# Gates of a state-space branch taken out of its scan, for two of four tiles

## The chip, the core and the metric

The kernel runs on one core of one Trainium2 chip. A core has five engines that run side by side, each through its own list of instructions in order: TensorE (PE in the profile: matrix products into PSUM banks), VectorE (DVE), ScalarE (ACT: functions of single elements), GpSimd (POOL: here it only issues indirect DMAs, the gathers of expert rows) and SyncE (SP: it issues the loads of weights). They wait for each other by semaphores. The metric is the time of one execution on the device in microseconds, lower is better.

## The reference, cut to what matters

Two blocks over 512 tokens of width 1024, all in float32. The change touches the first block's state-space branch:

```
def ssd_branch(z, xs, bs, cs, dt, valid, ...):
    xbc = silu(causal_dwconv(concat([xs, bs, cs]), conv_w) + conv_b) * valid
    ...
    y = ssd_chunked_scan(...)                 # 8 groups of 256 channels, state carried from chunk to chunk
    y = y + xh * d_skip
    y = group_rmsnorm(y * silu(z), norm_g, SSD_N_GROUPS)   # norm over each group's 256 channels
    return y @ w_out

proj = u @ w_in[l]        # z (2048 columns), xs, bs, cs, dt, sb, sc, sx, gates are its parts
merged = g[..., :D_MODEL] * y_ssd + g[..., D_MODEL:] * y_sc      # g = sigmoid(gates)
h = h + merged @ w_o[l]
ff = peer_ffn(u2, w_q, sub_keys, expert_u, expert_v)  # 8 heads x 16 experts a token: 128 rows of
                                                      # expert_u (dot products) and of expert_v (sum)
```

z is a product of the normed input with 2048 columns of w_in. Nothing in the scan needs it: it enters when y is done, and only the norm of y reads the result.

## The kernel before

The 512 tokens are four tiles of 128. Work is cut into small units, each with a share on one or more engines. Generators in Python yield them (`plan_scan`, `plan_sum`, `plan_choose`, `plan_experts`, the second block's `plan_attend` and `plan_feed`), `merge` interleaves two of them by their estimated cost, and `make_plan` joins all into one list. Every engine then walks through this list and issues its own part of each unit, so the list is the order on all engines. Each engine's branch for a unit stands in `tensor`, `vector`, `scalar`, `sync` and `gpsimd` in `build`.

The stages, in the order of the list:
- the scan of tile 0 (`plan_scan`, q = 0), its sum (`plan_sum`, q = 0: norm of y, transposes of y, products with the gate and output weights, sum into h),
- the choice of tile 0's experts (`plan_choose`) merged with the scan of tiles 1 to 3 (q = 1). The scan runs over 8 groups. Step g of it makes the products of group g (xs, bs, cs; then z; then the short convolution of column block g-1) and walks group g-1 through its three chunks: `back`, `cb`, `outer`, `y`, `state`,
- the sum of tile 1, then the choice of tile 1's experts (stages `query` and `top`), merged with the sum of tiles 2 and 3 (stages `late` 2 and `sum` 2) from the first quarter of the indices on; then the choice for tiles 2 and 3, and the second block.

All along, the experts' units are dealt in: `dot` (one of 128 dot products of a tile, VectorE, with a gathered row of 4 KB per token, 512 KB in all), `vrow` or `rows` (the weighted sum). `QUOTA` says for each stage, cut into equal parts by estimated cost, how many of them each part gets. `PIECES` cuts tile 1's choice into four quarters, and the gathers of a quarter may start when its indices (`chosen`, VectorE) are written. Gathered rows lie in a ring of 11, later 16, buffers; a gather is issued when the instruction that used its buffer is done.

z before the change: in step g, `zprod` half 0 multiplies tiles 1 and 2 (16 matmuls of 256 columns on TensorE), half 1 tile 3 (8 matmuls), with one load of 1024 KB ("wg", q, g, 2). ScalarE takes the Silu (`zkeep`), VectorE multiplies y by it in `state` (three multiplications of 128x256 a group), and ScalarE squares it for the norm (`yss`). The norm of y for tiles 2 and 3 (`ynorm` 2, in two parts: seven groups, then the last) stands in tile 1's sum, behind the merges of column blocks 2 and 4. In the sum of tiles 2 and 3 the transposes of y (`yturn`, 8 units of 4) come first; ScalarE copies them out, and the 8 column blocks follow: gate products (16 matmuls of 256 columns), products of y and of the short convolution (24), and on VectorE `merged`. The first gate product stands still earlier. `wo` multiplies the merged result by w_o and VectorE adds it to h.

Weights go through four buffers `wr`, shared by all these loads and filled in the order of the list; a load waits until the product that used its buffer last is done.

## Time and profile before

| | us |
|---|---|
| median of three runs | 2537.29 (2533.53 to 2545.41) |
| the profiled execution, in all | 2533.14 |
| its span in the trace | 2531.3 |
| TensorE busy | 2151.6 |
| VectorE busy | 1501.0 |
| GpSimd busy (it issues the gathers) | 1016.5 |
| ScalarE busy | 650.4 |

The views of the trace all count from the start of the span. The busy time by stretch tells how full each engine is, the granted clock of TensorE as a share of 2.4 GHz, and how busy the 16 DMA engines are. The order of time lists one engine's instructions and, in brackets, its idle time before one of them and what ended it. The chain of waits follows the last instruction back to what released it, step by step. A matmul in float32 leaves two records in the trace and a transpose one; the counts in the order of a program (below) are matmuls.

### The profile page before, as it was taken

The page shows a single profiled execution, that of the slowest core. Times are in us where ns is not written, and L with a number is a line of the kernel's source. Part 1 is how long each engine was busy: PE and PEld are TensorE (multiplying, and loading weights), DVE is VectorE, ACT ScalarE, POOL GpSimd, SP SyncE. Part 2 cuts the span into 40 slices and gives each one's busy share as a digit, 9 for nine tenths or more (in the row PEclk, how much of TensorE's full clock was granted, in tenths as well). Part 3 has the DMA queues.
Part 4 walks back from the last instruction along what each step waited for, and adds up shares of the span by engine and source line. Part 5 has one row for each costly group of instructions (what it writes and reads, how often), then busy time and mean ns, then how long its engine had stood idle before and what let it go on. Part 6 is the DMA issues. An engine that isn't in the chain of part 4 may idle for free.

```text
span 2531.3 us, 29184 instructions
## 1 busy us (share of the span) xinstructions
PE 2151.6 (85%) x10726; PEld 1515.9 (60%) x10726; DVE 1501.0 (59%) x3509; ACT 650.4 (26%) x1832; POOL 1016.5 (40%) x1028
## 2 busy tenths in 40 slices
PE   8999998999999998796775367376879799999998
PEld 7999785666666977674531255221265555545695
DVE  3441179999999458657445576810067755787321
ACT  6672235566555121001100101110022000001220
POOL 0000014555665204435466554666644544673000
PEclk9999999999998998898897678578887899999999
DMA  7776568999999969989899888999978998999585
GB/s 254 243 236 239 201 258 299 402 401 393 377 380 340 370 246 379 386 329 406 332 406 367 299 337 326 386 338 366 408 307 324 411 354 306 412 411 370 181 317 172
DMA packets 196750, 839.81 MB, mean 332 GB/s; under 512 B 22000, under 2 KB 22384, under 8 KB 164864
## 3 DMA queue, kind: packets, MB, share of 16 engines
q0 software_dynamic: 147456, 536.94, 55.0%
q1 hardware_dynamic: 43808, 290.72, 30.7%
q10 hardware_dynamic: 5344, 10.29, 1.3%
q8 instruction: 85, 1.39, 0.2%
q14 instruction: 57, 0.47, 0.1%
HBM read 835.70 MB, written 2.16 MB: 331 GB/s over the span
## 4 chain that ended last, share of the span: by engine, by line
PE 57%; DVE 20%; issue 9%; POOL 5%; ACT 5%; DMA 2%; another core or an unknown queue 1%; ACTq 0%; DVEq 0%
PE ps L1171 56%; DVE rows L2699 10%; POOL rows L1143 5%; DMA rows<-in_pv,eidxT 1%; DVE arena L2251 1%; DMA wr<-in_wgate 1%; DVE ps L2723 1%; DVE h L2723 1%; ACT arena L1694 1%; DVE rows L2165 0%; DVE arena L2313 0%; ACT L1831 0%; DVE rows L2163 0%; ACT arena L1825 0%
## 5 line engine op out<-in xcount | busy, mean ns | idle before, releaser
L1143 POOL DMA_INDIRECT rows<-in_pu,eidx x512 | 483.9, 945 | 918.5 <-DVE arena L2251 362.9
L1171 PE MATMUL ps<-arena,wr 128*128 128x128 f32 (+4 forms) x3968 | 778.5, 355 | 36.2 <-issue 24.1
L1171 PEld LDWEIGHTS ps<-arena,wr 128*128 128x128 f32 x3968 | 608.4, 195 | 184.2 <-issue 43.0
L2699 DVE CUSTOM_DVE_ANT_0 rows<-rows,ps 128x1024 f32<-128x1024 f32 x512 | 593.9, 1216 | 10.8 <-issue 5.6
L1171 PE MATMUL ps<-hT,wr 128*128 128x128 f32 (+2 forms) x1600 | 370.9, 390 | 49.4 <-issue 45.6
L1143 POOL DMA_INDIRECT rows<-in_pv,eidx x256 | 288.8, 1128 | 208.9 <-DVE h L2723 103.7
L1171 PEld LDWEIGHTS ps<-hT,wr 128*128 128x128 f32 x1600 | 262.7, 199 | 154.7 <-issue 63.6
L1143 POOL DMA_INDIRECT rows<-in_pv,eidxT x256 | 243.7, 952 | 158.9 <-issue 69.7
L1171 PE MATMUL ps<-rows,wz 128*32 128x512 f32 x1024 | 178.0, 761 | 86.6 <-DMA rows<-in_pv,eidxT 61.9
L1171 PE MATMUL ps<-wr,arena 128*128 128x256 f32 (+2 forms) x704 | 182.5, 415 | 1.6 <-ACT arena L1903 1.5
L2723 DVE SCALAR_TENSOR_TENSOR h<-rows,wgt,h 128x1024 f32<-128x1024 f32 x132 | 169.0, 1280 | 6.6 <-DMA rows<-in_pv,eidx 4.6
L2723 DVE SCALAR_TENSOR_TENSOR ps<-rows,wgt,ps 128x1024 f32<-128x1024 f32 x122 | 156.6, 1284 | 7.2 <-DMA rows<-in_pv,eidx 5.9
L1171 PEld LDWEIGHTS ps<-wr,arena 128*128 128x128 f32 x704 | 130.7, 194 | 48.8 <-issue 32.8
L1171 PEld LDWEIGHTS ps<-rows,wz 128*32 128x32 f32 x1024 | 38.5, 127 | 199.9 <-issue 197.5
L1171 PE MATMUL ps<-wr,fT 128*128 128x512 f32 x304 | 132.3, 593 | 2.2 <-issue 2.0
L2251 DVE SCALAR_TENSOR_TENSOR arena<-arena,vec 128x144 f32<-128x144 f32 (+2 forms) x160 | 74.8, 467 | 50.1 <-ACT arena L1754 43.0
L2355 DVE TENSOR_TENSOR arena<-arena,ps 128x256 f32<-128x256 f32 (+1 forms) x24 | 12.2, 509 | 152.2 <-PE ps L1171 152.2
L1171 PEld LDWEIGHTS ps<-wr,fT 128*128 128x128 f32 x304 | 57.5, 190 | 75.0 <-issue 75.0
L2000 ACT ACTIVATE fT<-ps 128x384 f32<-128x384 f32 (+1 forms) x44 | 16.9, 384 | 277.1 <-PE ps L1171 148.5
L2635 DVE TENSOR_TENSOR fT<-fT,ps 128x384 f32<-128x384 f32 (+1 forms) x44 | 18.5, 421 | 112.8 <-PE ps L1171 92.4
L1171 PE MATMUL ps<-arena 128*128 128x64 f32 (+3 forms) x352 | 66.0, 319 | 11.0 <-DVE arena L2310 6.4
L2621 DVE TENSOR_TENSOR h<-h,ps 128x512 f32<-128x512 f32 x8 | 5.5, 687 | 110.4 <-remote 88.3
(405 smaller groups left out, 2260.1 us busy)
## 6 DMA issues: line engine op xcount, KB each, us to landing
wr<-in_wg SPq DMA_DIRECT2D x48, 1024.0 KB
wr<-in_wgu SPq DMA_DIRECT2D x33, 1024.0 KB
wr<-in_wgate SPq DMA_DIRECT2D x24, 1024.0 KB
wr<-in_wso SPq DMA_DIRECT2D x24, 1024.0 KB
wr<-in_wq SPq DMA_DIRECT2D x16, 1152.0 KB
wr<-in_wsc SPq DMA_DIRECT2D x16, 1024.0 KB
wr<-in_wqku SPq DMA_DIRECT2D x15, 1024.0 KB
wr<-in_wdn SPq DMA_DIRECT2D x14, 1024.0 KB
```

What stands on the lines that cost most here:

```text
L1143: e.indirect_dma_start(ring[slot_of[i]], None, A[table], bass.IndirectOffsetOnAxis(ap=index[:, t, k:k + 1], axis=0)).then_inc(gathered[slo ...
L1171: return e.matmul(o, l, r, start=start, stop=stop, skip_group_check=True)
L1694: e.activation(dst[:, kk, col:col + w_], b[:, 128 * k:128 * k + w_], ACT.Copy, scale=gv[:, kk:kk + 1]).then_inc(*act.up("turn", tag, s, half))
L2000: e.activation(FD[t0]["fT"][:, j, :], b[:, 0:nr], ACT.Silu).then_inc(*act.up("silu", t0, j))
L2251: e.scalar_tensor_tensor(out=tx[:, c1:n] if k < 3 else xg[:, s_, c1:n], in0=x[:, k + c1:k + n], scalar=W["convw"][:, q4 + k:q4 + k + 1], i ...
L2355: e.tensor_tensor(flat, flat, b[:, 0:2 * nr], MUL).then_inc(*dve.up("mg", q, j))
L2621: e.tensor_tensor(hv, hv, b[:], ADD).then_inc(*dve.up("wout", t0, hf, t))
L2635: e.tensor_tensor(fT[:, j, :], fT[:, j, :], b[:, 0:nr], MUL).then_inc(*dve.up("fT", t0, j))
L2699: e.tensor_tensor_reduce(row, row, wide[:], 1.0, 0.0, MUL, ADD, dots[:, k:k + 1]).then_inc(*dve.up(*u))
L2723: e.scalar_tensor_tensor(out=sum_, in0=row, scalar=wgt[:, k:k + 1], in1=sum_, op0=MUL, op1=ADD).then_inc(*dve.up(*u))
```

## The change

`GATED = (1, 1)` says that only the first tile of each scan gets its gate inside it: tile 0 and tile 1. For tiles 2 and 3, z is left out of the scan, and a new loop at the head of their sum does it, group by group: a load of the same weights ("wzl"), the product `zlate` (16 matmuls), the Silu into the space that holds the transposed y later (two halves, used in turn), one multiplication of 128x512 on VectorE (`zmul`), two squares on ScalarE (`zsq`). Multiplication and squares run one and two groups behind the product. The norm of y of tiles 2 and 3 stands behind the loop and no longer in tile 1's sum. Of `QUOTA` only the parts of stage ("sum", 2) are new.

```diff
+GATED = (1, 1)
-('sum', 2): (4, 10, 2, 11, 13, 14, 0, 27)
+('sum', 2): (12, 18, 10, 11, 13, 5, 0, 12)
...
-            pl.add("zprod", q, g, half, p=min(2, nt - 2 * half) * mmc(256))
+            pl.add("zprod", q, g, half, p=min(2, GATED[q] - 2 * half) * mmc(256))
...
-        return [unit(s_) for s_ in range(4)] + [zunit(half) for half in range((nt + 1) // 2)]
+        return [unit(s_) for s_ in range(4)] + [zunit(half) for half in range((GATED[q] + 1) // 2)]
...
     if q == 2:
         yield "gated"
+        for g in range(G + 2):
+            if g < G:
+                pl.load(("wzl", g), A["wg"][g, 2], 2048, ("pe", "zlate", g))
+                pl.take(("zlate", g), "lo", ("act", "zlate", g))
+                pl.add("zlate", g, p=nt * mmc(256))
+                yield True
+            if 0 <= g - 1 < G:
+                pl.add("zmul", g - 1, v=vc(512))
+                yield True
+            if g > 1:
+                pl.add("zsq", g - 2)
+        for part in range(2):
+            pl.add("ynorm", 2, part, v=2 * vc((1792, 256)[part]))
+            yield True
     for i in range(4 * nt):
         pl.take(("yturn", q, i), "lo", ("act", "yturn", q, i))
...
-        if q == 1 and j in (2, 4):
-            pl.add("ynorm", 2, j // 4, v=2 * vc((1792, 256)[j // 4]))
...
+                elif kind == "zlate":
+                    g = u[1]
+                    w.wait_ge(*pe.at("wo", 1, 1, 1, 0))
+                    w.wait_ge(*pe.at(*u))
+                    if g > 1:
+                        w.wait_ge(*dve.at("zmul", g - 2))
+                    e.activation(zlate_of(g), bank[pl.bank[u][0]][:], ACT.Silu).then_inc(*act.up(*u))
...
+                elif kind == "zmul":
+                    g = u[1]
+                    yv = M[1]["yh"][:, g, 256:768]
+                    w.wait_ge(*act.at("zlate", g))
+                    w.wait_ge(*dve.at("yin", 1, g, 2))
+                    e.tensor_tensor(yv, yv, zlate_of(g), MUL).then_inc(*dve.up(*u))
...
                 elif kind == "ynorm":
-                    w.wait_ge(*act.at("yss", scan_of(q), 7 if part else 6))
+                    w.wait_ge(*act.at(*(("zsq",) if q == 2 else ("yss", q)), 7 if part else 6))
```

How the order moves, at three places. In these rows ps is PSUM, wr the weights, `128x256 x16` sixteen matmuls of 256 columns. First, TensorE in a group of the scan of tiles 1 to 3; the rows `ps<-wr,arena 128x256` are z. Before:

```order
L1171 MATMUL ps<-arena,wr 128x384 x8
L1337 MATMUL ps<-con,eidxT 128x128 x2
L1171 MATMUL ps<-arena 128x64 x4
L1171 MATMUL ps<-st,rows 128x256
L1171 MATMUL ps<-wr,arena 128x256 x16
L1309 MATMUL ps<-con,rows 128x128 x3
L1171 MATMUL ps<-rows 128x128
L1171 MATMUL ps<-wr,arena 128x256 x8
L1171 MATMUL ps<-arena 128x256
L1171 MATMUL ps<-arena,wr 128x384 x8
L1337 MATMUL ps<-con,eidxT 128x128 x2
```

and now:

```order
L1189 MATMUL ps<-arena,wr 128x384 x8
L1365 MATMUL ps<-con,eidxT 128x128 x2
L1189 MATMUL ps<-arena 128x64 x4
L1189 MATMUL ps<-st,rows 128x256
L1189 MATMUL ps<-wr,arena 128x256 x8
L1337 MATMUL ps<-con,rows 128x128 x3
L1189 MATMUL ps<-arena,wr 128x384 x8
L1189 MATMUL ps<-rows 128x128
L1189 MATMUL ps<-arena 128x256
L1189 MATMUL ps<-arena,wr 128x384 x8
L1365 MATMUL ps<-con,eidxT 128x128 x2
```

The second z product is gone and the first is halved: 8 matmuls a group where 24 stood. The count of `dot` and `vrow` units ahead of each group's last `state` is the same within one.

Second, TensorE in the choice of tile 1. `ps<-rows,wr 128x128 x16` is a query product, `ps<-wr,rows` the scores, `ps<-con,arena` (L1360, later L1388) a transpose of y, `ps<-con,vec` the row for the first dot products. Before:

```order
L1171 MATMUL ps<-con,vec 128x128 x8
L1360 MATMUL ps<-con,arena 128x128 x8
L1171 MATMUL ps<-rows,wr 128x128 x16
L1360 MATMUL ps<-con,arena 128x128 x4
L1171 MATMUL ps<-wr,rows 128x128 x2
L1360 MATMUL ps<-con,arena 128x128 x8
L1171 MATMUL ps<-rows,wr 128x128 x16
L1360 MATMUL ps<-con,arena 128x128 x8
L1171 MATMUL ps<-wr,rows 128x128 x2
L1360 MATMUL ps<-con,arena 128x128 x4
L1171 MATMUL ps<-arena,wr 128x256 x8
```

and now, from the same place:

```order
L1189 MATMUL ps<-con,vec 128x128 x8
L1189 MATMUL ps<-wr,arena 128x256 x16
L1189 MATMUL ps<-rows,wr 128x128 x16
L1189 MATMUL ps<-wr,rows 128x128 x2
L1189 MATMUL ps<-wr,arena 128x256 x16
L1189 MATMUL ps<-rows,wr 128x128 x16
L1189 MATMUL ps<-wr,rows 128x128 x2
L1189 MATMUL ps<-wr,arena 128x256 x16
L1189 MATMUL ps<-rows,wr 128x128 x16
L1189 MATMUL ps<-wr,rows 128x128 x2
L1189 MATMUL ps<-wr,arena 128x256 x16
L1189 MATMUL ps<-rows,wr 128x128 x16
```

and further on, to the end of the sum of tiles 2 and 3:

```order
L1189 MATMUL ps<-wr,rows 128x128 x2
L1189 MATMUL ps<-wr,arena 128x256 x48
L1388 MATMUL ps<-con,arena 128x128 x32
L1189 MATMUL ps<-arena,wr 128x256 x176
L1452 MATMUL ps<-con,xf 128x128
L1189 MATMUL ps<-arena,wr 128x256 x128
L1189 MATMUL ps<-wr,arena 128x512 x32
```

The transposes of y stood between the queries; now z stands there, 128 matmuls in all, and the 32 transposes and the 304 matmuls of the sum stand behind all of it.

Third, VectorE at the end of the choice of tile 1; `ISA rows,dots` is a dot product, L2355 and L2357 a merge. Before, from the last quarter of the indices (`eidx`) on:

```order
L2456 TENSOR_SCALAR eidx<-junk 128x32
L2461 TENSOR_REDUCE rows<-gate 128x8
L2463 RECIPROCAL rows<-rows 128x8
L2465 TENSOR_TENSOR gate<-gate,rows 128x128
L2355 TENSOR_TENSOR arena<-arena,ps 128x512
L2357 TENSOR_TENSOR arena<-arena 128x256
L2699 ISA rows,dots<-rows,ps 128x1024
L2699 ISA dots 128x1
L2699 ISA rows,dots<-rows,ps 128x1024
L2699 ISA dots 128x1
L2355 TENSOR_TENSOR arena<-arena,ps 128x512
L2357 TENSOR_TENSOR arena<-arena 128x256
```

and now, some rows behind the same place (L2385 is the multiplication by z, L2396 the large products of the norm):

```order
L2751 ISA rows,dots<-rows,ps 128x1024
L2751 ISA dots 128x1
L2385 TENSOR_TENSOR arena<-arena 128x512 x2
L2141 TENSOR_SCALAR held<-held 128x2x7
L2148 RECIPROCAL held<-held 128x2x7
L2150 TENSOR_TENSOR held<-held 128x2x7
L2152 TENSOR_TENSOR held<-held 128x2x7
L2154 TENSOR_SCALAR held<-held 128x2x7
L2156 TENSOR_TENSOR held<-held 128x2x7
L2396 TENSOR_TENSOR arena<-arena,held 128x7x256 x2
L2751 ISA rows,dots<-rows,ps 128x1024
L2751 ISA dots 128x1
```

Two column blocks had been merged when the last indices were written, now none has. Between the first and the last quarter of tile 1's indices VectorE had 31 dot products and has 11; from there to the choice of tiles 2 and 3 it had 66 and has 87.

## Rows read from the trace of the kernel before

**Rows 1.** The page: span, busy time by engine, chain of waits.

```profile
span 2531.3 us, 29184 instructions
...
PE 2151.6 (85%) x10726; PEld 1515.9 (60%) x10726; DVE 1501.0 (59%) x3509; ACT 650.4 (26%) x1832; POOL 1016.5 (40%) x1028
...
PE 57%; DVE 20%; issue 9%; POOL 5%; ACT 5%; DMA 2%; another core or an unknown queue 1%; ACTq 0%; DVEq 0%
```

**Rows 2.** Busy us by stretch (granted clock, DMA share, GB/s at the end).

```profile
core 0: us, PE busy (x) PEld busy (x) DVE busy (x) ACT busy (x) POOL busy (x), PEclk, DMA share, GB/s
400.00:800.00 400.00, 384.75 (x1525) 264.68 (x1524) 382.25 (x614) 234.00 (x669) 229.91 (x220) 0.99 1.00 385
941.30:1029.40 88.10, 73.14 (x374) 64.10 (x371) 76.86 (x284) 12.62 (x26) 40.10 (x42) 0.90 0.96 374
1029.60:1131.70 102.10, 85.97 (x372) 72.58 (x373) 52.48 (x96) 4.75 (x8) 41.61 (x45) 0.92 0.93 358
1131.70:1165.40 33.70, 26.66 (x63) 11.48 (x61) 30.30 (x54) 1.15 (x2) 21.36 (x23) 0.97 0.97 375
```

**Rows 3.** TensorE in order of time, group 0's z: start, us, what, records (two a matmul).

```profile
354.15 7.07 PE L1171 MATMUL ps<-wr,arena 128*128 128x256 f32 x32
...
365.52 3.62 PE L1171 MATMUL ps<-wr,arena 128*128 128x256 f32 x16
```

**Rows 4.** Groups by shape, 400 to 800 us: count, busy us, mean ns, idle before.

```profile
L2313 DVE TENSOR_TENSOR arena<-arena 128x512 f32<-128x512 f32 x14 | 9.7, 694 | 3.2 <-ACT arena L1831 2.1
...
L2333 DVE TENSOR_TENSOR arena<-arena,rows 128x256 f32<-128x256 f32 x21 | 8.9, 426 | 0.7
...
L1858 ACT ACTIVATE junk<-arena 128x256 f32<-128x256 f32 x21 | 8.8, 417 | 105.2 <-DVE arena L2333 89.0 <-DVE arena L2330 15.7 <-ACT arena L1784 0.6
...
L1773 ACT ACTIVATE rows<-ps 128x512 f32<-128x512 f32 x7 | 4.2, 597 | 0.1
...
L1858 ACT ACTIVATION_READ_ACCUMULATOR junk<-arena 128x1 f32 x21 | 3.9, 187 | 0.0
```

**Rows 5.** VectorE in order of time, norm of y of tiles 2 and 3.

```profile
844.14 0.42 DVE L2355 TENSOR_TENSOR arena<-arena,ps 128x256 f32<-128x256 f32 x1 [5.90 <-PE ps L1171]
...
844.92 0.17 DVE L2097 TENSOR_SCALAR held<-xf 128x14 f32<-128x14 f32 x1
845.37 0.24 DVE L2104 RECIPROCAL held<-held 128x14 f32<-128x14 f32 x1 [0.28 <-ACT held L1638]
...
846.48 3.96 DVE L2344 TENSOR_TENSOR arena<-arena,held 128x1792 f32<-128x1792 f32 x2
850.36 1.28 DVE L2723 SCALAR_TENSOR_TENSOR h<-rows,wgt,h 128x1024 f32<-128x1024 f32 x1
...
866.03 0.76 DVE L2344 TENSOR_TENSOR arena<-arena,held 128x256 f32<-128x256 f32 x2
```

**Rows 6.** Groups by shape, 290 to 400 us: the maxima of tile 0's choice.

```profile
L2163 DVE MAX8 arena<-arena 128x8 f32<-128x128 f32 x32 | 7.7, 282 | 22.2 <-ACT arena L1911 21.9
```

**Rows 7.** TensorE in order of time; the last two rows: chain of waits, 936 to 972.

```profile
935.93 1.04 PE L1360 MATMUL ps<-con,arena 128*128 128x128 f32 x8
936.80 3.74 PE L1171 MATMUL ps<-rows,wr 128*128 128x128 f32 x32
...
940.81 0.61 PE L1171 MATMUL ps<-wr,rows 128*128 128x128 f32 x4
...
956.00 1.11 PE L1360 MATMUL ps<-con,arena 128*128 128x128 f32 x4 [8.55 <-issue]
...
1130.73 27.63 PE L1171 MATMUL ps<-wr,arena 128*128 128x512 f32 x64
...
946.57 7.93 DMA rows<-in_pu,eidx
...
966.70 0.18 DVE junk L2405
```

**Rows 8.** The same columns for the dot products alone (two instructions each).

```profile
941.30:1029.40 88.10, 36.65 (x62) 0.90 0.96 374
```

**Rows 9.** ScalarE in order of time; last, one line's durations in ns (min/median/max).

```profile
845.13 0.21 ACT L1638 ACTIVATE held<-held 128x14 f32<-128x14 f32 x1 [16.53 <-DVE held L2097]
...
858.77 1.28 ACT L1634 ACT_TABLE_LOAD   x1
860.07 0.20 ACT L1634 ACTIVATE sm<-sm 128x1 f32<-128x1 f32 x1
...
L1879 ACT ACTIVATE arena<-ps,vec x16: 465/474/512, 936.6 to 964.9; 128x256 f32<-128x256 f32 x16
```

**Rows 10.** VectorE in order of time: first quarter of indices, two merges, last sum.

```profile
941.15 0.18 DVE L2456 TENSOR_SCALAR eidx<-junk 128x32 uint32<-128x32 f32 x1
...
1033.58 0.68 DVE L2355 TENSOR_TENSOR arena<-arena,ps 128x512 f32<-128x512 f32 x1
...
1131.00 0.69 DVE L2355 TENSOR_TENSOR arena<-arena,ps 128x512 f32<-128x512 f32 x1 [16.12 <-PE ps L1171]
...
1164.72 0.68 DVE L2365 TENSOR_TENSOR h<-h,ps 128x512 f32<-128x512 f32 x1
```

**Rows 11.** Busy us in stretches of 10 us, columns as in rows 2.

```profile
950.00:960.00 10.00, 4.00 (x12) 3.34 (x13) 8.47 (x30) 1.22 (x3) 7.50 (x8) 0.59 1.02 411
960.00:970.00 10.00, 9.73 (x56) 8.63 (x55) 6.50 (x33) 3.62 (x7) 1.30 (x2) 0.90 0.92 370
1050.00:1060.00 10.00, 2.30 (x5) 0.96 (x5) 7.85 (x14) 0.00 (x0) 7.51 (x9) 0.71 1.02 409
1060.00:1070.00 10.00, 5.46 (x12) 3.80 (x13) 0.00 (x0) 0.60 (x1) 1.85 (x2) 0.50 1.03 410
```

More of the change, by code:

```diff
@@ L328, in across @@
                 yield True
[L329 to L330 removed]
+            pl.add("state", q, g, c, v=vc(256) * (1 if k is None else 3 if k < GATED[q] else 2))
+            if k is not None and k < GATED[q]:
                 yield True
```

40 lines of the change are left out of this document (29 added, 11 removed).

## The prediction

> **What bounds the kernel now.** I read the head of the page first. The profiled execution has a span of 2531.3 us and 2533.1 us in all. TensorE is busy for 85% of it, and the chain of waits lies 57% on TensorE and 20% on VectorE [rows 1]. This average hides two different places, so I went to the busy time by stretch [rows 2]. In 400 to 800 us, the scan of tiles 1 to 3, TensorE is busy for 384.75 of 400 us, VectorE for 382.25, and the DMA share is 1.00. Three resources are full at once, and relief of one of them shows up only as far as the other two allow. From 941.3 us (the first quarter of tile 1's expert indices) to 1165.4 us (the last sum into h for tiles 2 and 3) TensorE is busy for 73.14 + 85.97 + 26.66 = 185.8 of 224.1 us. That second stretch has 38.3 us of TensorE idle, and the first has 15.
>
> So the question has two terms: A, what the scan gives back without the gates; B, what they cost where they now stand.
>
> **What moves.** One group's gates z for two tiles are 16 matmuls, 7.07 us [rows 3]. Eight groups make 56.6 us of TensorE. They leave the scan and come back between tile 1's query products. Nothing of TensorE's work disappears. The weights of z are loaded in the scan as before, for tile 1, and once more behind it: 8 loads of 1024 KB, 8.4 MB of new traffic. The multiplications by z shrink in number: 16 of 128x256 at 0.426 us (6.8 us) leave the scan [rows 4], and 8 of 128x512 at 0.694 us, the price of the nearest row of that shape [rows 4], come behind it. The 16 squares on ScalarE (0.42 + 0.19 us each [rows 4]) move too; ScalarE is busy for 234 of 400 us in the scan [rows 2] and I cost that at nothing. The norm of y of tiles 2 and 3 leaves tile 1's sum. There it took 5.4 us of VectorE in the larger part [rows 5], inside a stretch in which VectorE waits for TensorE (5.90 us just before it), so its departure gives nothing.
>
> **Term A, what comes back.** The order shows the same count of expert instructions ahead of each group's last state in the scan, within one, before and after; so the gathers of each group stay and so does VectorE's load, less 6.8 us.
> Group 0: its z products of tiles 2 and 3 stand on TensorE ahead of the last scores of tile 0's choice, 7.1 us in all [rows 3]. VectorE's first maxima wait 21.9 us there for scores copied by ScalarE [rows 6], so TensorE is what it waits for. I take 5 of the 7.1 us, since the last scores are not the whole wait.
> Groups 1 to 7: TensorE gets 49.5 us of slack, but VectorE is then the bound. It gives its 6.8 us of multiplications, and I add a quarter of its 17.7 idle us (400 less 382.25), 4 us, for waits that end with TensorE.
> A = 5 + 6.8 + 4 = 16 us. The upper bound has all of VectorE's idle time gone: 7.1 + 6.8 + 17.7 = 31.6. The lower bound is 0: the DMA share is already 1.00, and the same bytes must pass.
>
> **Term B, what the new place costs.** I follow TensorE from 941.3 us, in the order of the changed kernel.
> (a) The z products now begin where the transposes of y stand, at 935.9 us [rows 7], and alternate with queries 4 to 7. That is 56.6 + 4 x 3.74 + 5 scores x 0.61 = 74.7 us, of which 5.4 fall before 941.3. The idle 8.55 us behind the burst of first gathers stays (the chain has a gather's 7.93 us there [rows 7]). The last z product ends at 69.3 + 8.55 = 77.9 us after the mark. VectorE is ready earlier: of its 76.86 busy us up to the fourth quarter of the indices 36.65 are 31 dot products [rows 2, 8]; 11 remain, so some 23 us fall away there and 4 multiplications (2.8 us) come. Two queues carry the new steps here. On ScalarE the Silu of group g waits for VectorE's product of group g-2, and behind it stand the copies of queries and scores that TensorE and VectorE need. The first such product stands behind the second decoding, which begins at 966.7 us now [rows 7]; group 2's z leaves TensorE at 966 to 974 us by the sum above. The two meet, so I cost it at nothing; if that cover fails, each late product costs its delay once. On SyncE's queue the loads of z stand between those of the queries and wait for the same four buffers; one takes 1.05 MB / 374 GB/s = 2.8 us alone, inside a product of 7.07 us and a query of 3.74.
> (b) Now a wait with nothing beside it. The norm needs the last group's z: Silu 0.60 [rows 4], product 0.69, two squares 1.2, then the table load for the square root 1.28 + 0.20, the root 0.21, and VectorE from its reciprocal to the end of both large products 5.0 [rows 5, 9]. 9.2 us. The transposes of y need that norm, and everything that stands behind them on TensorE queues with them: the next gate product has its weights but stands later in the order. Before, that norm lay in tile 1's sum, and its parts had ended at 850.4 and 866.8 us [rows 5].
> (c) The transposes then go at the pace of ScalarE's 16 copies at 0.474 us [rows 9]: 7.6 us.
> (d) 304 matmuls of 256 columns at 7.07 / 16 us are 134.4 us. In the trace the merges of one column block follow each other in (1131.00 - 1033.58) / 5 = 19.5 us [rows 10] (both ends of the stretch are rows there too), not in 40 x 0.442 = 17.7: contention and a slow clock are in it. For six whole blocks that adds 10.8. 145.2 us.
> (e) The last product, 27.63 us [rows 7], and the sum into h, 0.68 us [rows 10]: 28.3 us. Before, 27 dot products stood between the last merge and the next choice, and VectorE was busy for 30.30 of the last 33.7 us [rows 2]; the new deal leaves 12 there, so TensorE sets the end.
> Sum: 77.9 + 9.2 + 7.6 + 145.2 + 28.3 = 268.2 us against 224.1. B = +44 us.
> Bounds: with no idle in (a), the transposes at their own 1.04 us per 8 (4.2 us [rows 7]) and (d) at 17.7 a block, it is 245.4 us, +21. With the 8.4 MB paid in full at the stretch's 374 GB/s [rows 2], 22.4 us more, +66.
> Behind this stage tile 1 has had 98 dot products where it had 97, the rest of its experts follows in the same order, and I expect the shift to be carried to the end.
>
> **The rules of the skill that speak here.** First the clock. After that idle 8.55 us the granted clock is 0.59 in 950 to 960 us and 0.90 in the next ten [rows 11]. The lower level is 1.2 GHz against 2.4; 8.2 + 2.0 us were spent at it, worth 5.1 us of lost work. The Trainium skill (TensorE: Matmul & The Clock Gate, section HAM oscillation) says that waits between bursts of matmuls let the clock fall and that the next burst starts slow, each time. By that rule step (b) costs 5.1 us more. It is the fourth case below. Second the table load. The load takes 1.28 us, and the next ScalarE instruction starts 1.30 us after the load's start [rows 9]. The Trainium skill (ScalarE: Activation LUTs, section What ACT_TABLE_LOAD costs) adds a drain of about 1.38 us to each switch; by it (b) would be 1.4 us longer. The row shows no such drain, so I leave it out.
>
> **The forecast and its rivals.** Net is 44 - 16 = +28 us: 2533.1 + 28 = 2561 for an execution like the profiled one. That one is 4.2 us below the median 2537.3, so the forecast for the median is **2565 us**. Chance 0.50.
> Rival 1, faster: TensorE, not VectorE, sets the scan's pace. For it: 96% busy there, and a chain that is mostly TensorE's. Against it: VectorE is 95.6% busy in the same stretch. All 56.6 us come back: 2537.3 - 56.6 + 44 = 2525 us, and with B at its lower bound 2502. It decides from A = 44 us on, 5.5 us in each of eight groups, and 7.1 us are to be had in each. Chance 0.15.
> Rival 2, about the same: the 38.3 us of idle in the second stretch take the work in, B = +21, and A = 16 stays: 2542 us. For it: in 1050 to 1070 us TensorE is busy for only 7.8 us [rows 11]. Against it: the wait (b) is new, and the sum's blocks cannot start before it. Chance 0.15.
> Rival 3, dearer: the second load of the weights is a transfer that nothing hides, since gathers fill the DMA queues to 0.93 to 0.97 [rows 2]. B = +66: 2587 us. Chance 0.12.
> Rival 4, the clock falls in the new wait and the transposes and first gate products run at half speed: 2570 us. Chance 0.08.
> That the change does not do what it says can be left out: the order shows 8 instead of 24 matmuls of z in a group of the scan, and 128 of them behind it.
>
> **How the numbers follow.** Both bounds of both terms give 2537.3 + 21 - 31.6 = 2527 and 2537.3 + 66 = 2603; rival 1 lies at 2525. The range is 2520 to 2600. 0.5% is 12.7 us, about what a measurement can tell from no change. Slower than that are the forecast and rivals 3 and 4, less the part of the forecast near its lower edge: 0.67. Within it is rival 2 with that part: 0.18. Faster: 0.15.
>
> **What would show it.** A: the time from the first dot product of tile 0 to the last multiplication of the scan shortens by about 11 us, and VectorE's busy share there rises above 97%. B: from the first quarter of tile 1's indices to the last sum into h of tiles 2 and 3, about 268 us instead of 224; a gap of some 9 us on TensorE ahead of 32 transposes; blocks of the sum at 18 to 20 us. The forecast is wrong if the scan shortens by 40 us or more, if that gap is covered, or if the time behind 1165 us, which I take as unchanged, shrinks because more gathers have landed.

## The result and the profile after

The changed kernel has a median of 2566.89 us (2547.59 to 2583.0, 20 runs) beside 2536.51 us for the kernel before in the same comparison: a ratio of 1.0121, 95% interval 1.0102 to 1.0139, so 30 us slower. 2565 was forecast. The profiled execution took 2575.5 us, 9 us above the median.

The page of the changed kernel, the lines that answer to [rows 1]:

```profile
span 2573.7 us, 29167 instructions
...
PE 2155.4 (84%) x10726; PEld 1520.6 (59%) x10726; DVE 1500.5 (58%) x3501; ACT 636.4 (25%) x1818; POOL 1024.9 (40%) x1028
...
PE 56%; DVE 22%; issue 9%; ACT 4%; another core or an unknown queue 3%; POOL 3%; DMA 1%; DVEq 0%; ACTq 0%; SPq 0%
```

TensorE is busy for 3.8 us more than before and VectorE for 0.5 less; nearly all of the 42.4 us of added span is idle time on both, so it has to be looked for by place. This table holds the start of marked VectorE instructions in the traces (us). "After again" is a second profiled execution of the changed kernel, told of below.

| mark | before | after | after again |
|---|---|---|---|
| first merge of tile 0's sum | 218.4 | 220.0 | 220.1 |
| first dot product of tile 0 | 389.7 | 389.4 | 387.3 |
| first merge of tile 1's sum | 832.2 | 830.3 | 827.1 |
| first quarter of tile 1's indices | 941.2 | 938.3 | 935.1 |
| fourth quarter of them | 1029.4 | 1014.1 | 1009.3 |
| last merge of the sum of tiles 2, 3 | 1131.0 | 1179.3 | 1174.9 |
| last sum into h, tiles 2, 3 | 1164.7 | 1206.7 | 1202.3 |
| last dot product of tile 1 | 1224.7 | 1262.0 | 1258.2 |
| end | 2531.3 | 2573.7 | 2553.3 |

From the first dot product to the first merge of tile 1 the changed kernel takes 440.9 us where it was 442.5. From the first quarter of the indices to the last sum it takes 268.4 where it was 223.6, or 269.1 where it was 224.2 with that sum's own time. From there to the end it is 1367.0 against 1366.6, but 1351.0 in the second trace.

Busy us by stretch in the changed kernel (busy us and records of PE, PEld, DVE, ACT and POOL, then granted clock, DMA share, GB/s). The first line answers to the first of [rows 2]; the others cover the new stage and what follows it:

```profile
400.00:800.00 400.00, 357.29 (x1309) 230.15 (x1309) 384.65 (x612) 213.32 (x628) 239.51 (x223) 0.94 1.00 390
...
938.30:1014.20 75.90, 65.15 (x360) 58.61 (x359) 55.62 (x246) 12.64 (x33) 21.10 (x22) 0.91 0.81 304
1014.30:1179.40 165.10, 146.99 (x664) 127.32 (x664) 103.64 (x190) 22.19 (x51) 76.38 (x81) 0.93 0.96 373
1179.40:1207.40 28.00, 27.28 (x64) 11.78 (x62) 14.05 (x25) 1.15 (x2) 8.30 (x9) 1.00 0.87 333
1207.40:1262.00 54.60, 31.14 (x136) 26.66 (x136) 40.39 (x88) 9.49 (x24) 27.97 (x31) 0.80 0.86 330
```

In the scan TensorE has 27.5 us less to do in these 400 us, VectorE is as full as before (384.65 against 382.25), and the DMA share is still 1.00. TensorE gained idle time there that nobody uses, and its granted clock fell from 0.99 to 0.94.

TensorE of the changed kernel in order of time (start, us, engine, line, operation, tiles, records; idle before and what ended it):

```profile
933.08 7.07 PE L1189 MATMUL ps<-wr,arena 128*128 128x256 f32 x32
939.99 3.73 PE L1189 MATMUL ps<-rows,wr 128*128 128x128 f32 x32
...
962.68 5.97 PE L1189 MATMUL ps<-rows,wr 128*128 128x128 f32 x32 [7.74 <-DMA wr<-in_wq]
...
998.14 20.89 PE L1189 MATMUL ps<-wr,arena 128*128 128x256 f32 x96
1030.58 1.94 PE L1388 MATMUL ps<-con,arena 128*128 128x128 f32 x8 [11.56 <-DVE arena L2396]
1032.80 6.06 PE L1388 MATMUL ps<-con,arena 128*128 128x128 f32 x24 [0.28 <-issue]
1038.65 41.70 PE L1189 MATMUL ps<-arena,wr 128*128 128x256 f32 x192
```

The first line is z of group 0, the line of 96 records z of groups 5 to 7. Then comes the new wait of 11.56 us for the norm (L2396), the transposes in 8.1 us, and the sum's blocks, without a gap for 47 us (four short pauses of 6.0 us in all follow). What the 11.56 us are made of shows on VectorE and ScalarE. VectorE first:

```profile
1014.13 0.23 DVE L2508 TENSOR_SCALAR eidx<-junk 128x32 uint32<-128x32 f32 x1
...
1016.12 0.69 DVE L2385 TENSOR_TENSOR arena<-arena 128x512 f32<-128x512 f32 x1
...
1019.61 1.46 DVE L2385 TENSOR_TENSOR arena<-arena 128x512 f32<-128x512 f32 x2
1023.81 0.17 DVE L2141 TENSOR_SCALAR held<-held 128x14 f32<-128x14 f32 x1 [2.74 <-ACT junk L1902]
1025.37 0.24 DVE L2148 RECIPROCAL held<-held 128x14 f32<-128x14 f32 x1 [1.39 <-ACT held L1666]
...
1026.47 3.96 DVE L2396 TENSOR_TENSOR arena<-arena,held 128x1792 f32<-128x1792 f32 x2
```

and ScalarE:

```profile
1016.88 1.28 ACT L1895 ACT_TABLE_LOAD   x1 [3.65 <-DVE arena L2385]
...
1019.76 0.58 ACT L1895 ACTIVATE arena<-ps 128x512 f32<-128x512 f32 x1
...
1023.20 0.42 ACT L1902 ACTIVATE junk<-arena 128x256 f32<-128x256 f32 x1
1023.53 0.19 ACT L1902 ACTIVATION_READ_ACCUMULATOR junk<-arena 128x1 f32 x1
1023.73 1.28 ACT L1662 ACT_TABLE_LOAD   x1
1025.03 0.20 ACT L1662 ACTIVATE sm<-sm 128x1 f32<-128x1 f32 x1
```

The last z product ends at 1019.03. ScalarE then does a Silu and six more squares, since the squares of two earlier groups still stand behind this Silu in its list, and only then loads the table.

But TensorE is not what this chain starts from. On VectorE four of the eight multiplications by z (L2385) stand behind the last indices (1014.13), with dot products between them. The Silu of group 6 has to wait for the first of these four (3.65 us of idle time on ScalarE, then a table load), and the last Silu starts only when ScalarE has worked off what stands before it. From the last indices to the first transpose it is 16.45 us. It is 16.44 or 16.45 us in eight traces, in the one too where TensorE has hardly any z work (the experiments below). So VectorE's choice of experts sets the start of the transposes here, and TensorE is just behind it.

### The profile page after: what moved, and what is told of

It reads as the page before. It is cut to its first block, busy times and chain, and to the rows that moved or that the text cites. A ratio compares the mean times of both kernels' runs of the same rounds, so it can differ in the third digit from the quotient of the medians.

```text
span 2573.7 us, 29167 instructions
## 1 busy us (share of the span) xinstructions
PE 2155.4 (84%) x10726; PEld 1520.6 (59%) x10726; DVE 1500.5 (58%) x3501; ACT 636.4 (25%) x1818; POOL 1024.9 (40%) x1028
## 4 chain that ended last, share of the span: by engine, by line
PE 56%; DVE 22%; issue 9%; ACT 4%; another core or an unknown queue 3%; POOL 3%; DMA 1%; DVEq 0%; ACTq 0%; SPq 0%
PE ps L1189 55%; DVE rows L2751 8%; POOL rows L1161 3%; DVE arena L2295 1%; DVE arena L2209 1%; DVE h L2775 1%; DVE ps L2775 1%; DVE arena L2207 1%; DVE arena L2211 1%; ACT arena L1722 1%; DVE arena L2357 1%; DVE arena L2488 1%; DVE rows L2295 0%; DVE arena L2321 0%
## 5 line engine op out<-in xcount | busy, mean ns | idle before, releaser
L1189 PE MATMUL ps<-hT,wr 128*128 128x128 f32 (+2 forms) x1600 | 365.1, 388 | 31.7 <-issue 27.9
L1189 PE MATMUL ps<-rows,wz 128*32 128x512 f32 x1024 | 170.1, 754 | 88.5 <-DMA rows<-in_pv,eidxT 61.8
L1189 PEld LDWEIGHTS ps<-arena 128*128 128x128 f32 (+1 forms) x352 | 50.1, 205 | 40.3 <-DVE arena L2354 25.5
```

Of the source, the lines that this page charges most:

```text
L1189: return e.matmul(o, l, r, start=start, stop=stop, skip_group_check=True)
```

## Experiments: does TensorE's relief reach the scan's end?

Two theories of term A. In one, VectorE sets the pace of the scan and TensorE's relief is worth next to nothing. In the other, TensorE's relief comes back. The texts below name two more: TensorE sets the pace, but its lower clock ate the gain (theory P), and the DMA queues set it (theory D). Seven traces in which the changed kernel's scan was left as it is (the kernel itself twice, and five variants edited elsewhere) give 439.6 to 441.0 us for the scan, so differences of a microsecond say nothing.

**The z products back in the scan.** The changed kernel, with the 16 matmuls a group of tiles 2 and 3 computed in the scan too; the results are not used.

```diff
-                    for c in range(2 * half, min(GATED[q], 2 * half + 2)):
-                        o = 256 * (c - 2 * half)
+                    for c in range(2 * half, 3 if q else 1):
+                        o = 256 * min(1, c - 2 * half)
```

> The changed kernel, but in each group of the scan TensorE makes the z products of tiles 2 and 3 as before (24 matmuls instead of 8, the results of 16 unused); everything else, the late products too, stays as changed. Theory V (VectorE sets the scan's pace, TensorE's freed time was never the limit): the time stays that of the changed kernel, about 2567 us within 6, and the stretch from the first dot product of tile 0 to the first merge of tile 1 stays at 441 us. Theory P (TensorE sets it, and its lower granted clock in the lighter scan ate the gain): the lighter scan gained nothing only because the clock fell, so with full load the clock comes back and the time also stays, but then the granted clock in 400 to 800 us must be 0.99 and TensorE's busy time above 380 us with VectorE idle for more than 25. Theory T (TensorE's time does count one for one): 2567 + 50 = 2617 us.

Measured: 2564.02 us, ratio 1.0121 (1.0072 to 1.017), the changed kernel's own. The scan took 444.3 us. Its busy time by stretch:

```profile
400.00:800.00 400.00, 389.30 (x1534) 266.69 (x1532) 381.13 (x608) 214.01 (x628) 235.01 (x220) 0.98 0.99 386
```

TensorE has its 389 busy us back and the clock its 0.98; the time is the same within what is measured. The interval of the ratio leaves room for 12 us either way, so the scan in the trace says more: it is 3.3 to 4.7 us longer than the seven others. That is what TensorE's 49 us are worth there. Theory P asked for over 25 us of idle time on VectorE and this row has 18.9; the tap in the kernel before (below) speaks against it more clearly.

**The multiplications back in the scan.** The changed kernel with 16 unused VectorE multiplications of 128x256 in that scan.

```diff
+                        elif q == 1:
+                            then()
+                            e.tensor_tensor(m[f"zs{g % 2}"][:, k, :], yc, yc, MUL).then_inc(...)
```

> The changed kernel with 16 more multiplications on VectorE in tile 1 to 3's scan, of the size of those taken out (128x256, about 0.43 us each, 6.8 us together), into a buffer nobody reads. If VectorE alone sets this scan the scan goes from about 440 us to 445 to 449 and the time by 5 to 8 us, ratio 1.014 to 1.0155. If waits between the engines take them in, the scan stays at 438 to 443 us, ratio 1.011 to 1.013. The stretch in the trace tells more than the ratio here.

Measured: 2570.44 us, ratio 1.0161 (1.013 to 1.0192). The scan took 444.5 us beside 439.6 to 441.0: 3.5 to 4.9 of the 6.8 us came through, a little less than the 5 to 9 us named. The z products and the multiplications do not add up, though: either alone brings the scan to 444.3 or 444.5 us, and the kernel before, which has both, took 442.5 us, and 441.8 in the trace with the new deal. Why is open.

**One tap of the convolution less on VectorE, in both kernels.** It leaves out one of three taps in the scan of tiles 1 to 3, 19.8 us of VectorE, first in the changed kernel, then in the kernel before; the edit is the same.

```diff
-                    for k in range(1, 4):
+                    for k in (1, 3) if q else range(1, 4):
```

> The changed kernel without one of the three taps that VectorE adds in the scan of tiles 1 to 3 (part of the computation is left out: 32 instructions of 128x384 at 0.62 us, 19.8 us of VectorE). Theory V: the scan shortens by about 18 to 20 us and the time is 2547 to 2550 us. Theory D (the gathers and the weights on the DMA queues set the pace, share 1.00 there): the scan stays at 441 us and the time at 2567, since no byte is saved.

Measured: 2548.66 us, ratio 1.0042 (1.0006 to 1.0079), 18 to 20 us (by median or ratio) below the changed kernel. The scan shrank to 427.8 us, by 12 to 13 of VectorE's 19.8 us and not by 18 to 20; the rest of the gain lies outside it. No byte was saved, so the DMA queues, busy for a share of 1.00, were no bound for these 12 to 13 us.

> The kernel before, without the same tap as in tap_after (part of the computation is left out; 19.8 us of VectorE in the scan of tiles 1 to 3). Theory V (VectorE alone sets the scan's pace, with or without the gates): the same 16 to 18 us come back as in the changed kernel, ratio 0.993 to 0.994. If TensorE, 96% busy there, is a second bound close behind VectorE: less than half of that, ratio above 0.997. That difference is what the change's freed time is worth once VectorE is relieved.

Measured: 2516.45 us, ratio 0.9933 (0.9907 to 0.9959), 17 us below the kernel before. The scan: 429.1 us against 442.5. Here TensorE still has all its z work, and VectorE's relief comes through all the same: TensorE was no close second bound behind it, and it did not set the pace, at whatever clock. The two scans without the tap (427.8 and 429.1 us) are only 1.3 us apart, though one holds the gates of tiles 2 and 3 and the other does not.

**VectorE's load moved to ScalarE, in the kernel before.** The product of x with its decay (`xw`), one instruction of 128x256 a chunk on VectorE, becomes four of ScalarE in the scan of tiles 1 to 3.

```diff
+                            e.activation(m[f"xw{c % 2}"][0:w_, 64 * h:64 * h + 64],
+                                         m[f"xdt{c % 2}"][0:w_, 64 * h:64 * h + 64], ACT.Copy,
+                                         scale=m["te"][0:w_, c, 4 * g + h:4 * g + h + 1])
...
+                    if q:
+                        continue
```

> The kernel before, with one product of the scan of tiles 1 to 3 (x times dt and the decay to the chunk's end, 24 instructions of 128x256, 10.2 us of VectorE) made by ScalarE instead, in four pieces of 64 columns each. The result is the full computation. Theory V: VectorE is relieved by 10.2 us, of which about three quarters show, as with the tap: ratio 0.997. If TensorE is the close second bound, or ScalarE's longer chain (some 0.9 us more a chunk) counts: 1.000 or above.

Measured: 2541.45 us, ratio 1.0027 (1.0001 to 1.0054). No gain. VectorE's busy time in 400 to 800 us fell to 371.71, but the scan took 445.2 us. VectorE's largest waits in that stretch (line, waited for: us in all, times, longest):

```profile
DVE arena L2324 <- ACT arena L1840: 7.1, 3, 2.7
DVE arena L2260 <- ACT arena L1754: 6.6, 6, 1.9
```

Before, the largest such entry was 2.1 us. ScalarE, 64% busy, is not full, but by these waits the work given to it stands in the chain in front of VectorE. Work that is taken away (the tap) came back; this work, moved to a neighbour in the same chain, did not.

## Experiments: what makes the new place cost 45 us?

**Seven eighths of the late products gone.** The changed kernel makes the late z with one of eight steps: 16 matmuls instead of 128, 49.5 us of TensorE less.

```diff
-                        for k in range(8):
+                        for k in range(1):
...
-                                   wt[:, 256 * k:256 * k + 256], k == 0, k == 7)
+                                   wt[:, 256 * k:256 * k + 256], k == 0, True)
```

> The changed kernel with one of the eight matmul steps of each late z product (part of the computation is left out: 112 of 128 matmuls, 49.5 us of TensorE); loads, Silu, products and norm stay. If B is TensorE's time, as the sum says, the stretch from the first quarter of tile 1's indices to the last sum into h shortens from 269 by 35 to 49 us and the time is 2518 to 2532. If B is the chain behind the products (Silu, product, squares, norm) or the second traffic, it shortens by under 15 us: 2552 or more.

Measured: 2552.0 us, ratio 1.0069 (1.0041 to 1.0096), so 13 to 15 us less than the changed kernel and not 35 to 49. The stage from first index to last sum took 258.5 us against 268.4. TensorE in order of time in this run:

```profile
940.57 5.47 PE L1189 MATMUL ps<-rows,wr 128*128 128x128 f32 x32 [4.12 <-DMA wr<-in_wq]
...
958.68 6.66 PE L1189 MATMUL ps<-rows,wr 128*128 128x128 f32 x32 [11.33 <-DMA wr<-in_wq]
...
973.02 6.33 PE L1189 MATMUL ps<-rows,wr 128*128 128x128 f32 x32 [6.37 <-DMA wr<-in_wq]
...
998.15 2.05 PE L1189 MATMUL ps<-wr,arena 128*128 128x256 f32 x4 [7.08 <-ACT arena L1895]
1018.06 1.94 PE L1388 MATMUL ps<-con,arena 128*128 128x128 f32 x8 [17.86 <-DVE arena L2396]
```

and on VectorE the last indices:

```profile
1001.61 0.23 DVE L2508 TENSOR_SCALAR eidx<-junk 128x32 uint32<-128x32 f32 x1
```

Where z stood, TensorE now waits for the query weights, for the Silu that must follow VectorE's product two groups back, and for a norm that comes behind VectorE's choice. The products of z were laid over these waits. The last of them now ends at 1000.2 us, 17.9 us ahead of the transposes and not 11.6, and still the transposes stand 1018.06 - 1001.61 = 16.45 us behind the last indices, as in the changed kernel. So what the products cost in the stage is what they hold up the choice: from the first to the last quarter of the indices it is 65.9 us here and 75.8 there, and those 10 us are the whole difference of the two stages.

What is left, 258.5 against 223.6 us with hardly any z work, is 35 us. The order accounts for it best: the transposes of y, and behind them all eight blocks of the sum, start after the choice. In the kernel before, 120 of the 304 matmuls of the sum, three blocks' worth, had ended on TensorE by 1028.5 us, ahead of the last indices at 1029.4. VectorE had merged one block by then, at 1006.7, and not two; the second and the third merge follow at 1030.2 and 1033.6 [rows 10].

**The late products twice.** The other side of the same question: each of the late products made twice over, 56.6 us more.

```diff
-                    for c in range(2):
+                    for c in (0, 1, 0, 1):
```

> The changed kernel with the 128 late z products of tiles 2 and 3 made twice over (the second pass gives the same numbers), 56.6 us more of TensorE at 442 ns each, ahead of the norm. Taking 49.5 us of them away gave back only 13. If that was because the query weights and VectorE's choice are next behind these products and hidden by them now, then more products have nothing left to hide beside and are paid in full: 51 to 57 us over the changed kernel, ratio 1.032 to 1.035. If the stage has slack in general (later blocks make up for what is lost ahead of them, or a longer stage lets more gathers land), less comes through: 15 to 35 us, ratio 1.018 to 1.026.

Measured: 2611.88 us, ratio 1.0327 (1.0294 to 1.0359): 45 us more by the medians, 52 by the ratios, and in the trace 318.9 us for the stage where it was 268.4, so 50. The changed kernel stands at the kink: less TensorE work here gives back 10 to 15 us of 49.5, more is paid nearly in full. The busy time of its first part, to the fourth quarter of the indices:

```profile
936.30:1043.60 107.30, 101.52 (x520) 89.02 (x519) 55.23 (x246) 11.31 (x29) 21.08 (x22) 0.95 0.56 206
```

TensorE is busy for 95% there, and the choice takes 107 us instead of 76. The transposes:

```profile
1079.99 1.94 PE L1388 MATMUL ps<-con,arena 128*128 128x128 f32 x8 [10.87 <-DVE arena L2396]
```

Here they stand 36.5 us behind the last indices and not 16.45, and ScalarE's last Silu waits for TensorE's product. So now TensorE sets their start. Its wait is 10.87 us, against 11.56 in the changed kernel, where VectorE is 0.7 us later than TensorE.

**An eighth of the second load.** The late products as they are, but from 128 KB of weights a group.

```diff
-                pl.load(("wzl", g), A["wg"][g, 2], 2048, ("pe", "zlate", g))
+                pl.load(("wzl", g), A["wg"][g, 2][:, 0:256], 256, ("pe", "zlate", g))
...
-                                   wt[:, 256 * k:256 * k + 256], k == 0, k == 7)
+                                   wt[:, 0:256], k == 0, k == 7)
```

> The changed kernel with an eighth of each second load of z's weights, and the eight steps of a product reading the same 256 columns (the values are wrong, the work on the engines is the same; 7.3 of 8.4 MB of traffic are gone). If the second traffic is hidden, the time stays at 2567 us within 6. If it is paid for at 374 GB/s, 20 us come back: 2547.

Measured: 2556.5 us, ratio 1.0091 (1.0061 to 1.0121). That is 7.6 us less by the ratios and 10 by the medians, with intervals that just overlap. The stage took 265.9 us, and 266.2 to 268.4 in five traces in which it was left as it is. So the stage shows 0 to 3 us, and the time some 8 to 10 of the 20 us that the dear case asks for these 7.3 MB, which is not clear of noise.

**A cover for the new wait.** The changed kernel with the gate product of the second column block between the last z product and the norm.

```diff
+        yield from gate_products(1)
         for part in range(2):
             pl.add("ynorm", 2, part, v=2 * vc((1792, 256)[part]))
...
-    yield from gate_products(AHEAD_GATES[q] - 1)
+    if q < 2:
+        yield from gate_products(AHEAD_GATES[q] - 1)
```

> The changed kernel with the gate product of column block 1 (16 matmuls, 7.07 us of TensorE, its weights loaded early) moved from behind the transposes of y of tiles 2 and 3 to between the last late z product and the norm. The trace of the changed kernel shows 11.56 us of TensorE idle there. If that idle is a wait with nothing beside it, 7 us of work go into it: ratio to the kernel before 1.0121 less 0.0028, 1.009, and the gap ahead of the transposes falls to 4 to 5 us. If what follows is bound by loads or VectorE instead, the ratio stays 1.012.

Measured: 2561.55 us, ratio 1.0109 (1.0071 to 1.0148). The median cannot tell it from the changed kernel. The trace can, and shows the cover at work:

```profile
994.06 20.89 PE L1191 MATMUL ps<-wr,arena 128*128 128x256 f32 x96
1014.78 7.07 PE L1191 MATMUL ps<-arena,wr 128*128 128x256 f32 x32
1029.35 1.94 PE L1390 MATMUL ps<-con,arena 128*128 128x128 f32 x8 [7.50 <-DVE arena L2398]
1031.57 6.06 PE L1390 MATMUL ps<-con,arena 128*128 128x128 f32 x24 [0.28 <-issue]
1038.64 21.61 PE L1191 MATMUL ps<-arena,wr 128*128 128x256 f32 x99 [1.02 <-ACT arena L1925]
```

7.07 us of work lie in the wait, and the stage takes 262.4 us instead of 268.4 (266.2 to 268.4 in the five traces). The wait was a real price, but 7.50 us of idle remain behind the product, and not 4 to 5. The last z product ended at 994.06 + 20.89 = 1014.95 us, so that 14.4 us lie between it and the transposes, and not 11.56: the cover stretched what it covered by 2.8 us. ScalarE shows how:

```profile
1019.64 1.28 ACT L1939 ACT_TABLE_LOAD   x1
1021.89 0.60 ACT L1939 ACTIVATE arena<-ps 128x512 f32<-128x512 f32 x1 [0.96 <-PE ps L1191]
1022.50 1.28 ACT L1664 ACT_TABLE_LOAD   x1
```

The gate product brings its sigmoid (L1939) along, with a table load of its own and a wait for TensorE, and both stand ahead of the table load for the root. From 1019.64 to 1022.50 it is 2.86 us.

## Experiments: what happens behind the stage?

The forecast left everything behind the last sum as it was. Most traces said otherwise.

**The changed kernel with the old deal of dot products.**

```diff
-('sum', 2): (12, 18, 10, 11, 13, 5, 0, 12)
+('sum', 2): (4, 10, 2, 11, 13, 14, 0, 27)
```

> The changed kernel with the deal of expert rows in the sum of tiles 2 and 3 as before the change. If the new deal matters through VectorE's dot products at the stage's end (27 there instead of 12), the stretch from the first quarter of tile 1's indices to the last sum into h grows from 269 by about 6 us and the ratio is 1.014 to 1.015. If the deal is of no account, 1.012.

Measured: 2574.22 us, ratio 1.0152 (1.0115 to 1.0189), 7 us above the changed kernel by the medians, but the intervals of the two ratios overlap. The stage is 270.2 us, 2 to 4 longer, and not 6. The last dot product of tile 1 comes 72.6 us behind the last sum, where nine traces with the new deal have 54 to 56. From the last sum to the end it is 1383.0 us in this one trace, the slowest of its six runs.

**The kernel before with the new deal**, the same edit the other way round.

> The kernel before with the new deal of the 81 rows' dots over the sum of tiles 2 and 3 and nothing else (12, 18, 10, 11, 13, 5, 0, 12 in place of 4, 10, 2, 11, 13, 14, 0, 27). In the changed kernel the new deal was worth 8 us, all of them behind the stage (the last dot of tile 1 came 55 us behind the last sum instead of 73). If the changed kernel's shorter tail comes from the deal, this kernel gains the same way: ratio 0.996 to 0.998. If the deal only fits the longer stage, in which more rows have landed, the blocks here wait for rows instead: ratio 1.000 to 1.006.

Measured: 2534.65 us, ratio 1.0008 (0.9974 to 1.0043). The stage took 232.9 us, 9.3 more than before, and the rest 1355.9, 10.7 less, of which 9.2 lie ahead of the last dot product. Busy time between the last sum and the last dot product of tile 1, for this kernel:

```profile
1173.40:1224.20 50.80, 29.93 (x136) 25.68 (x136) 39.90 (x88) 9.49 (x24) 28.11 (x30) 0.82 0.90 344
```

the changed kernel with the old deal:

```profile
1203.10:1275.70 72.60, 30.34 (x136) 26.59 (x136) 43.29 (x94) 9.60 (x24) 31.86 (x35) 0.71 0.78 298
```

and the kernel before:

```profile
1165.40:1224.70 59.30, 31.92 (x136) 26.99 (x136) 41.92 (x92) 9.58 (x24) 30.16 (x33) 0.76 0.93 360
```

No engine is full in any of them, and the number of gathers that GpSimd still issues there goes with the length: 30, 31 (the changed kernel, above), 33, 35. In bytes it is 50.8 us x 344 GB/s = 17.5 MB, 18.0, 21.3 and 21.6 MB. The count of dot products dealt ahead of this point is the same in both deals, 81. But a dot product done earlier frees its ring buffer earlier, and the next gather runs earlier. In the kernel before, the early dot products cost the stage 9.3 us, since its blocks wait for VectorE (TensorE waits 7.4 and 14.3 us for a merge, where the longest such wait was 2.5), and it comes to nothing. In the changed kernel they cost the stage nothing: it is 2 to 4 us longer with the old deal.

**The changed kernel once more.**

> The changed kernel once more, for a second trace. In the first one the stretch from the last sum into h of tiles 2 and 3 to the end was 1367 us, as in the kernel before (1366.6, and 1366.1 and 1367.1 in two variants of it), though that trace was 9 us above the kernel's median, and in five variants of the changed kernel it was 1347 to 1358. If the changed kernel gives back behind the stage, it is 1350 to 1360 here; if not, 1364 to 1369. The scan of tiles 1 to 3 should be 439 to 441 us and the stretch from the first quarter of tile 1's indices to the last sum 268 to 271 us.

Measured: 2555.09 us. The scan is 439.8 us, the stage 267.2, and the rest 1351.0. In nine traces of the changed kernel and its variants with the new deal the rest took 1346.9 to 1367.0 us, 1355.7 on average; the first trace was the longest of them. In three traces with the old place and the old deal it took 1366.6, 1366.1 and 1367.1 (the kernel before, the one with `xw` on ScalarE and the one without the tap). Of these 11 us on average, 4 lie ahead of the last dot product (55.1 us behind the last sum, on average, against 59.2). The other 7 lie behind it, where single traces of the nine differ by up to 19 us; no run shows what they come from.

## Why the forecast held, and where it did not

**The balance in its terms**, from traces. The stretch from the first merge of tile 0 to the first dot product, which holds group 0, is 169.4 and 167.2 us against 171.4: 3 us back on average. The scan is 440.9 and 439.8 against 442.5 and 441.8: 2 us back. The new stage costs 45 more. Behind it 11 come back on average. 45 - 3 - 2 - 11 = 29 us, against 28 forecast and 30 measured. So the total came out by luck: two misses of opposite sign cancel, A by 11 us and the tail by 11.

**Term A** was mis-sized: 5 us where 16 stood. Its parts:
- Group 0, "I take 5 of the 7.1 us": about 3. The reason given was a misreading, shown below, and with the z products back in the scan the stretch took 169.8 us, so that by this trace half of the 3 us at most is theirs. Where the rest comes from is open.
- VectorE's 6.8 us of multiplications and "a quarter of its 17.7 idle us": 2 us together. The mechanism was right, since it is VectorE that sets this scan (of the tap's 19.8 us 12 to 13 came back in the scan and 17 to 20 in the time), and hardly TensorE (3 to 5 us of 49). But its idle time did not shrink: 442.5 - 418.08 = 24.4 us in the scan before, 440.9 - 413.62 = 27.3 after. VectorE's share of 400 to 800 us went to 96.2%, not above 97.

The 21.9 us of [rows 6] are one single wait, and z of group 0 started only at 354.15 us [rows 3]. VectorE in order of time, kernel before:

```profile
309.34 0.49 DVE L2163 MAX8 arena<-arena 128x8 f32<-128x128 f32 x2 [21.91 <-ACT arena L1911]
```

The wait ends 45 us before this z product, and the changed kernel has it just as long (21.93 us). A grouped row does not say when its idle time fell.

The whole scan by busy time, of the kernel before and then of the changed kernel:

```profile
389.70:832.20 442.50, 419.98 (x1730) 294.78 (x1731) 418.08 (x667) 257.35 (x737) 252.31 (x240) 0.97 0.98 375
```

```profile
389.40:830.30 440.90, 388.32 (x1505) 258.36 (x1506) 413.62 (x657) 233.61 (x694) 257.72 (x240) 0.92 0.97 377
```

**Term B**, 44 forecast and 45 measured. By its steps:
- (a) last z product 77.9 us behind the mark: 1019.03 - 938.3 = 80.7. The number is nearly right, and the step that leads on from it is not: "VectorE is ready earlier" missed. The last indices are written 75.8 us behind the mark, but four multiplications by z and three dot products stand behind them, and the transposes follow the choice by 16.45 us and not the last product. The Silu's wait for VectorE, costed at nothing because it is covered for group 2, is not covered for group 6 (3.65 us). Without seven eighths of the z products they start 82.3 us behind the mark instead of 92.3. The idle 8.55 us became 7.74, now behind the query weights. Three things lie close together here (TensorE, weight loads, VectorE's choice), as the products taken away and doubled show.
- (b) new wait 9.2 us: 11.56. Most of the missing 2.4 are ScalarE's squares: the table load waits for six of them, up to 1023.7 us, where two were counted. Where TensorE's product comes last, the wait is 10.87 us; the other 0.7 is VectorE's choice.
- (c) transposes 7.6: 8.1. ScalarE's pace is not all of it, as the clock shows (below).
- (d) and (e), 145.2 and 28.3: 1207.4 - 1038.65 = 168.8 us against 173.5. A block took (1179.32 - 1093.44) / 5 = 17.2 us and not 19.5. The pace of before held 16 us of TensorE's idle time (13.0 with no releaser in the profile, 2.5 behind a merge) and a clock of 0.92. These five blocks had no idle time and a clock of 0.98; the first three took (1093.44 - 1038.65) / 3 = 18.3 us each, with the pauses in them. The bound of 17.7 was the better value.
- "I expect the shift to be carried to the end": this step failed. 11 us came back on average. The deal of dot products moves the last dot product of tile 1 in both kernels (by 9 and by some 17 us), and 4 of the 11 us lie ahead of it; the cause of the rest is open. The forecast had named the case (more gathers landed) but gave it no price.

**The rivals.** TensorE sets the scan: wrong, by the unused products (ratio unchanged) and by the tap in the kernel before. The idle takes the work in: wrong as a sum, since the stage grew by 45 us; yet half right as a mechanism, since the z products are mostly laid over other waits and the 35 us come from the sum's blocks, which lost their place beside the choice. Not hidden load: by the run with an eighth of the load it is 8 to 10 us of 20, not clear of noise, and at most 3 of them in the stage. The clock: it fell as that case says and cost little. Busy us by stretch of the changed kernel for the wait, the transposes and the ten us behind:

```profile
1019.00:1030.50 11.50, 0.03 (x1) 0.00 (x0) 7.12 (x13) 6.17 (x21) 5.57 (x6) 0.62 0.94 347
1030.50:1038.60 8.10, 7.58 (x32) 6.12 (x33) 7.62 (x19) 5.58 (x15) 3.71 (x4) 0.50 0.70 228
1038.60:1048.60 10.00, 10.00 (x48) 8.84 (x47) 4.34 (x8) 3.01 (x5) 4.75 (x6) 0.99 0.95 350
```

The granted clock is 0.50 for the transposes, that is 1.2 GHz, and 8 transposes take 1.94 us instead of 1.04 [rows 7]. The gate products behind them start at 0.99. TensorE is busy for 7.58 of the 8.10 us, and ScalarE's copies wait for it three times (0.48, 0.35 and 0.35 us), so the slow clock does count. In the run with the late products made twice, the clock came back during the transposes:

```profile
1079.90:1085.00 5.10, 4.21 (x21) 3.36 (x21) 4.62 (x13) 3.29 (x10) 1.30 (x2) 0.67 0.35 104
1085.00:1087.10 2.10, 1.82 (x13) 1.35 (x14) 2.10 (x5) 2.08 (x6) 1.50 (x2) 1.00 0.34 57
```

There all 32 took 7.06 us instead of 8.07. So the price is 1 us or a little more, not 5.1; at full clock ScalarE's copies set a floor, four in 1.69 us. By the rule of the Trainium skill (TensorE: Matmul & The Clock Gate, section HAM oscillation) the burst behind a wait starts slow; the trace agrees, with 0.50 in the transposes behind the 11.56 us. For the table load the row repeats what [rows 9] had: load at 1023.73, next instruction at 1025.03, 1.30 us. The added drain that the Trainium skill states (ScalarE: Activation LUTs, section What ACT_TABLE_LOAD costs) does not show here either.

**The size of the stage's price** is settled by runs, its split only in part. That the sum's blocks lost their place beside the choice is read from the order and from the 35 us that stay without z. No run shows it alone: the transposes cannot stand ahead of the late gates, since the norm of y needs these.

## What to carry to other kernels

Taking work from an engine that is 96% busy gives next to nothing if another sets the pace of that stretch. One run decides it: give the removed work back, unused, and see whether the time moves. Work put into a stage costs a maximum, not a sum: what it displaces (here three blocks' products that ran beside the choice) can cost more than the work, and a run with the new work nearly gone shows that. To find what sets a point in time, compare its distance to each candidate over several variants: the one distance that stays the same (here 16.45 us to the last indices) names it. A change of deal that moves no work across a mark can still move the time behind it, because buffers come free at other moments; so the stretch behind the edited stage needs its own term.

## What was not expected of the hardware

The scan's granted clock fell from 0.99 to 0.94 in 400 to 800 us when TensorE got less to do, and rose to 0.98 when the unused products were put back; VectorE and the time hardly saw it. Two executions of the same program differed by 16 us in the 1351 to 1367 us behind the stage, and by 1.2 us in the 268 of the stage; what scatters there is not known.
